# First loads in smaller pieces behind dummy matmuls, and state-space batches with their small products regrouped

**Profiler page.** How to read it: one execution, slowest core, us unless ns; L and a number is a source line. 1 busy time by engine, 2 the same in 40 slices (tenths; PEclk the granted TensorE clock), 3 DMA queues, 4 the chain that set the end, 5 groups by cost and what they waited for, 6 DMA issues and landing times.

```text
span 3034.8 us, 41372 instructions
## 1 busy us (share of the span) xinstructions
PE 3010.3 (99%) x15348; PEld 2529.5 (83%) x15348; DVE 2269.9 (75%) x2837; ACT 1244.0 (41%) x1593; POOL 361.8 (12%) x524
## 2 busy tenths in 40 slices
PE   8999999999999999999999999999999999999998
PEld 7888887888888888888888788888888888888887
DVE  6766646868887666777765788888888888888875
ACT  5233352213234333444442454444444444344433
POOL 0211100111110111001000200000000000011123
PEclk9999999999999999999999999999999999999999
DMA  5444353876765444344342256666666666588774
GB/s 189 145 129 138 121 205 119 329 272 220 269 231 197 167 166 166 125 160 165 126 153 97 111 177 180 177 176 180 173 173 171 169 174 180 184 228 228 228 228 159
DMA packets 120797, 544.95 MB, mean 180 GB/s; under 512 B 22304, under 2 KB 22576, under 8 KB 80880
## 3 DMA queue, kind: packets, MB, share of 16 engines
q1 hardware_dynamic: 63856, 321.15, 29.7%
q0 software_dynamic: 53232, 195.38, 23.4%
q10 hardware_dynamic: 3600, 26.98, 2.3%
HBM read 434.13 MB, written 37.76 MB: 155 GB/s over the span
## 4 chain that ended last, share of the span: by engine, by line
PE 98%; DVE 2%; DMA 0%; ACT 0%; issue 0%; DVEq 0%; ACTq 0%
PE PS L1983 18%; PE PS L1539 16%; PE PS L1541 15%; PE PS L1540 15%; PE PS L1986 9%; PE PS L2052 3%; PE PS L2050 3%; PE PS L2053 3%; PE PS L2018 1%; PE PS L2019 1%; PE PS L2020 1%; PE PS L1852 1%; PE PS L1592 1%; PE PS L1594 1%; PE PS L1593 1%; PE PS L1840 1%
## 5 line engine op out<-in xcount | busy, mean ns | idle before, releaser
L1539 PE MATMUL PS<-XHL,WH 128*128 128x512 f32 x1952 | 765.5, 392 | 0.3 <-DVE BB L2550 0.2
L1541 PE MATMUL PS<-XHL,WL 128*128 128x512 f32 x1952 | 760.0, 389 | 0.0
L1540 PE MATMUL PS<-XHL,WH 128*128 128x512 f32 x1952 | 759.7, 389 | 0.0
L982 ACT ACTIVATE WH<-RAW 128x2048 fp32r<-128x2048 f32 x137 | 262.0, 1913 | 473.2 <-PE PS L1541 470.7
L1539 PEld LDWEIGHTS PS<-XHL,WH 128*128 128x128 f32 x1952 | 366.4, 188 | 82.5 <-issue 5.7
L1541 PEld LDWEIGHTS PS<-XHL,WL 128*128 128x128 f32 x1952 | 366.4, 188 | 76.8
L1540 PEld LDWEIGHTS PS<-XHL,WH 128*128 128x128 f32 x1952 | 366.6, 188 | 75.0 <-issue 0.2
L2069 DVE TENSOR_TENSOR WL<-RAW,WH 128x2048 fp32r<-128x2048 f32 x136 | 311.1, 2287 | 86.4 <-ACT WH L982 86.3
L1327 ACT ACTIVATE QH<-RAW 128x1024 fp32r<-128x1024 f32 x210 | 222.3, 1060 | 251.4 <-PE PS L1986 242.6
L1983 PE MATMUL PS<-XHL,QH 128*128 128x512 f32 x1008 | 316.6, 395 | 0.0
L2923 DVE TENSOR_TENSOR QL<-RAW,QH 128x1024 fp32r<-128x1024 f32 x210 | 256.6, 1223 | 58.2 <-ACT QH L1327 58.2
(11 more groups left out here) (442 smaller groups left out, 5268.5 us busy)
## 6 DMA issues: line engine op xcount, KB each, us to landing
RAW<-w_units_dram SPq DMA_DIRECT2D x228, 1024.0 KB, 4.8
ADA<-w_ada_dram POOLq DMA_DIRECT2D x112, 512.0 KB, 5.6
ADAQ<-w_ada_dram POOLq DMA_DIRECT2D x80, 512.0 KB, 5.5
A<-w_units_dram SPq DMA_DIRECT2D x32, 1024.0 KB, 7.9
SUM<-RAW POOLq DMA_DIRECT2D x42, 512.0 KB, 4.5
RAW<-SUM POOLq DMA_DIRECT2D x42, 512.0 KB, 4.5
FRAW<-f_dram SPq DMA_DIRECT2D x4, 2048.0 KB, 13.4
A<-A POOLq DMA_DIRECT2D x8, 1024.0 KB, 8.3
```

The costliest lines, as they stand in the source:

```text
L982: act.activation(WH[:, slot, :], RAW[:, slot, :], ACT.Copy).then_inc(hi_ready, 1)
L1539: pe.matmul(PS[:, bank, :], wh, rh[:, x, :], start=k == 0, stop=False)
L1540: pe.matmul(PS[:, bank, :], wh, rl[:, x, :], start=False, stop=False)
L1541: ins = pe.matmul(PS[:, bank, :], wl, rh[:, x, :], start=False, stop=k == n - 1)
```

**Timings so far.**

| what | value |
|---|---|
| time, median of 3 runs | 3036.13 us (3036.07 to 3036.3) |
| profiled execution | 3036.46 us, its span 3034.8 us |
| TensorE matmul busy | 3010.3 us (99%) |
| VectorE busy | 2269.9 us (75%) |
| ScalarE busy | 1244.0 us (41%) |
| chain that ended last | TensorE 98%, VectorE 2% |
| TensorE waits in the first 600 us | one, 9.2 us, for the first x tile |

**Task.**

```python
def first_block(...):
    hn = rmsnorm(h, norm_gain[i])
    proj = hn @ w_in[i]                      # 2048 -> 4096
    ...
    yb = ssm_mixer(ssm_in, ...) * jax.nn.silu(ssm_gate)
    h = h + jnp.concatenate([ya, yb], axis=-1) @ w_out[i]
    ...

def ssm_mixer(...):                          # 64 groups of 16 channels, 64 complex states each
    ...
    bu_re = jnp.einsum('blgc,gnc->blgn', u32, bb_re)
    bu_im = jnp.einsum('blgc,gnc->blgn', u32, bb_im)
    ...
    _, _, s_re, s_im = lax.associative_scan(
        _scan_combine, (a_re_t, a_im_t, bu_re, bu_im), axis=1)
    y = (jnp.einsum('blgn,gcn->blgc', s_re, c_re.astype(f32))
         - jnp.einsum('blgn,gcn->blgc', s_im, c_im.astype(f32))
         + d_skip.astype(f32).reshape(N_SSM_GROUPS, SSM_GROUP) * u32)
    ...
```

**Modification.** At the start: x is loaded in seven pieces instead of five (the first two are one tile each) and each of the first two units in three pieces instead of two (a quarter, a quarter, a half); the order of loads, copies and subtractions is changed accordingly; ScalarE at first loads only the gains that it needs; GpSimd's first loads wait for the last piece of x; six matmuls on a zeroed tile run on TensorE ahead of the first pair. In the batches: `kernels` multiplies with 128 columns of the drive rows and fills 128 PSUM partitions, of which the first 16 are read as before; `tokens_turned` runs two units later than before, directly ahead of `readout`, and its source has a tile of its own; VectorE does `scan` ahead of the low part of the next unit's weights. A few semaphores are merged.

```diff
-X_LOADS = [(0, 2), (2, 4), (4, 8), (8, 12), (12, 16)]
+X_LOADS = [(0, 1), (1, 2), (2, 4), (4, 6), (6, 8), (8, 12), (12, 16)]
+PIECES = [0, 4 * P, 8 * P, 16 * P]
+WARM = 6
...
-    YS = at("YS", 60 * K, [P, S])
+    YS7 = at("YS7", 60 * K, [P, S])
...
+    YS = [at("YS", S0 + 45600, [P, S])] * (MIX_TILES - 1) + [YS7]
...
 # SyncE
+            x_load(0)
             first_load(0, 0)
-            x_load(0)
             x_load(1)
+            x_load(2)
+            first_load(1, 0)
             first_load(0, 1)
-            first_load(1, 0)
-            x_load(2)
-            first_load(1, 1)
             x_load(3)
             x_load(4)
+            first_load(1, 1)
+            first_load(0, 2)
+            x_load(5)
+            x_load(6)
+            first_load(1, 2)
...
             def scan_swapped(t):
                 sp.wait_ge(r_ready, t + 1)
-                if t >= 1:
-                    sp.wait_ge(yt_done, t)
...
 # GpSimd
-            gp.wait_ge(x_loaded[0], 16)
+            gp.wait_ge(x_loaded[6], 16)
             gp.dma_start(CON[:, :], con_d).then_inc(con_loaded, 16)
...
 # ScalarE
-            act.dma_start(VEC[:, :], vec_d).then_inc(vec_loaded, 16)
-            first_hi(0, 0)
+            act.dma_start(VEC[:, V_G1:V_G1 + DT], vec_d[:, V_G1:V_G1 + DT]).then_inc(vec_loaded, 16)
             act.wait_ge(vec_loaded, 16)
             x_hi(0)
+            first_hi(0, 0)
             x_hi(1)
+            x_hi(2)
+            first_hi(1, 0)
             first_hi(0, 1)
...
             x_square(0)
+            input_hi(2)
             x_square(1)
             x_square(2)
-            input_hi(2)
+            input_hi(3)
             x_square(3)
-            input_hi(3)
...
 # TensorE
             def first_pair():
+                pe.wait_ge(out_read, READ0)
+                for _ in range(WARM):
+                    pe.matmul(PS[:, 7, 0:2 * P], TMP[:, 0:P], TMP[:, 0:2 * P], start=True, stop=True,
+                              skip_group_check=True)
                 for u, c in ((0, 0), (1, 0), (0, 1), (1, 1), (0, 2), (0, 3), (1, 2), (1, 3)):
                     if c == 0:
                         pe.wait_ge(half_lo, u + 1)
+                    if c == 1:
+                        pe.wait_ge(half_lo, u + 3)
...
             def kernels(t):
...
+                drive_rows = BF[:, :, :].rearrange("p a n -> p (a n)")
                 for g in range(BG):
                     c = SSM_C * g
-                    ins = pe.matmul(PS[0:16, 2 + g // 4, g % 4 * P:(g % 4 + 1) * P], BF[:, 0, c:c + SSM_C],
+                    ins = pe.matmul(PS[:, 2 + g // 4, g % 4 * P:(g % 4 + 1) * P], drive_rows[:, c:c + P],
                                     H[:, t % 2, g, 0:P], start=True, stop=True)
...
+                if 12 <= n <= 27 and n % 3 == 0:
+                    tokens_turned((n - 12) // 3)
                 if 9 <= n <= 27 and n % 3 == 0:
                     readout((n - 9) // 3)
...
-                if 10 <= n <= 28 and n % 3 == 1:
-                    tokens_turned((n - 10) // 3)
                 if n == 29:
+                    tokens_turned(6)
                     readout(7)
...
 # VectorE
+            v.memset(TMP[:, 0:2 * P], 0.0)
             v.drain().then_inc(out_read, READ0)
...
+                t = scan_batch(n)
+                if t is not None:
+                    scan(t)
                 if n >= 3:
                     prep_lo(n + 1, (n + 1) % 2)
...
-                t = scan_batch(n)
                 if t is not None:
-                    scan(t)
                     carried(t)
```

More of the change, by code:

```diff
@@ L105 @@
 LAG = 1
+PRM_ROPE = 4
 U_LAST, O_LAST = U_QKV + 42, O_QKV + 42
@@ L386, in build @@
         half_hi, half_lo, half_used = sem("half_hi"), sem("half_lo"), sem("half_used")
+        quarter_loaded = [sem("quarter_loaded0"), sem("quarter_loaded1")]
         x_loaded = [sem(f"x_loaded{n}") for n in range(len(X_LOADS))]
@@ L405, in build @@
         sig_ready, sig_used, ple_loaded = sem("sig_ready"), sem("sig_used"), sem("ple_loaded")
-        saved, misc_loaded, rope_v, rope_a, lam_v, lam_a = (
-            sem(n) for n in ("saved", "misc_loaded", "rope_v", "rope_a", "lam_v", "lam_a"))
+        saved, misc_loaded = sem("saved"), sem("misc_loaded")
         rope_ready, vt_ready, vtr_done, vs_ready, qk_done = (
@@ L440, in _, with first_load @@
         def _(sp):
[L441 to L446, removed]
+            def first_load(n, k):
+                sem = (quarter_loaded, half_loaded, raw_loaded)[k][n]
+                sp.dma_start(RAW[:, n, PIECES[k]:PIECES[k + 1]], w_units[n, :, PIECES[k]:PIECES[k + 1]])\
                   .then_inc(sem, 16)
@@ L1061, in token_copy, with first_hi @@
                 act.wait_ge(y_done, t + 1)
-                act.activation(YS[:, :].rearrange("p (j g c) -> p g j c", j=CQ, g=4),
+                act.activation(YS[t][:, :].rearrange("p (j g c) -> p g j c", j=CQ, g=4),
                                PS[:, 7, :].rearrange("p (g j c) -> p g j c", j=CQ, g=4), ACT.Copy)\
                    .then_inc(ys_ready, 1)
[L1066 to L1070, removed]
+            def first_hi(n, k):
+                act.wait_ge((quarter_loaded, half_loaded, raw_loaded)[k][n], 16)
+                part = slice(PIECES[k], PIECES[k + 1])
+                act.activation(WH[:, n, part], RAW[:, n, part], ACT.Copy)\
+                   .then_inc((half_hi, half_hi, hi_ready)[k], 1)
             def x_hi(n):
@@ L1080, in x_square @@
                    .then_inc(sq_ready, 1)
-            act.dma_start(VEC[:, :], vec_d).then_inc(vec_loaded, 16)
-            first_hi(0, 0)
+            act.dma_start(VEC[:, V_G1:V_G1 + DT], vec_d[:, V_G1:V_G1 + DT]).then_inc(vec_loaded, 16)
             act.wait_ge(vec_loaded, 16)
             x_hi(0)
+            first_hi(0, 0)
             x_hi(1)
+            x_hi(2)
+            first_hi(1, 0)
             first_hi(0, 1)
-            first_hi(1, 0)
-            x_hi(2)
-            first_hi(1, 1)
             x_hi(3)
             x_hi(4)
+            first_hi(1, 1)
+            first_hi(0, 2)
+            x_hi(5)
+            x_hi(6)
+            first_hi(1, 2)
+            act.dma_start(VEC[:, V_G1 + DT:V_W], vec_d[:, V_G1 + DT:V_W]).then_inc(vec_loaded, 16)
             x_square(0)
+            input_hi(2)
             x_square(1)
             x_square(2)
-            input_hi(2)
+            input_hi(3)
             x_square(3)
-            input_hi(3)
+            act.wait_ge(vec_loaded, 32)
             rms_sqrt(act, 1, 1.0 / D)
@@ L1196, in rope_sines @@
             def rope_sines(k):
-                act.wait_ge(rope_v, k + 1)
+                act.wait_ge(prm_v, PRM_ROPE + k + 1)
                 act.activation(RT[:, 3 + 2 * k, :], RT[:, 1, :], ACT.Sin)
-                act.activation(RT[:, 2 + 2 * k, :], RT[:, 1, :], ACT.Sin, scale=0.5).then_inc(rope_a, 1)
+                act.activation(RT[:, 2 + 2 * k, :], RT[:, 1, :], ACT.Sin, scale=0.5).then_inc(prm_a, 1)
             for n in range(DT):
@@ L1205, in _ @@
                 if n == 6:
-                    act.wait_ge(lam_v, 1)
-                    act.activation(SM1[:, 18:20], SM1[:, 16:18], ACT.Exp).then_inc(lam_a, 1)
-                    act.wait_ge(rope_v, 3)
+                    act.wait_ge(prm_v, PRM_ROPE + 4)
+                    act.activation(SM1[:, 18:20], SM1[:, 16:18], ACT.Exp).then_inc(prm_a, 1)
+                    act.wait_ge(prm_v, PRM_ROPE + 3)
                     act.dma_start(rope_d, RT[:, 2:6, :]).then_inc(rope_saved, 16)
@@ L1601, in third @@
             def third(n, o, p, bank, x0):
-                pe.wait_ge(half_lo, 2 + p)
+                pe.wait_ge(half_lo, 4 + p)
                 pe.wait_ge(out_read, READ0 + o - 3)
@@ L1668, in kernels @@
                     pe.wait_ge(ks_ready, t)
-                if t >= 2:
-                    pe.wait_ge(y_read, t - 1)
+                if t >= 3:
+                    pe.wait_ge(y_read, t - 2)
+                drive_rows = BF[:, :, :].rearrange("p a n -> p (a n)")
                 for g in range(BG):
                     c = SSM_C * g
-                    ins = pe.matmul(PS[0:16, 2 + g // 4, g % 4 * P:(g % 4 + 1) * P], BF[:, 0, c:c + SSM_C],
+                    ins = pe.matmul(PS[:, 2 + g // 4, g % 4 * P:(g % 4 + 1) * P], drive_rows[:, c:c + P],
                                     H[:, t % 2, g, 0:P], start=True, stop=True)
@@ L1720, in tokens_turned @@
                 pe.wait_ge(ys_ready, t + 1)
-                pe.wait_ge(ks_ready, min(t + 2, MIX_TILES))
+                pe.wait_ge(ks_ready, min(t + 3, MIX_TILES))
+                if t >= 1:
+                    pe.wait_ge(y_read, t)
                 for j in range(CQ):
@@ L1724, in tokens_turned @@
                         ins = pe.matmul(PS[64 * par:64 * par + 64, 2, NCH * j:NCH * j + NCH],
-                                        YS[:, 64 * j:64 * j + 64], IDENT[:, 64 * par:64 * par + 64],
+                                        YS[t][:, 64 * j:64 * j + 64], IDENT[:, 64 * par:64 * par + 64],
```

(47 more changed lines are left out.)

**Predicted.** The prediction took TensorE to bound the kernel (99% of the span): 3036.1 us less 3.3 for the start and 1.7 for the batches gives 3031.1 us, range 3029.0 to 3033.4.

**Outcome.** The kernel now needs 1.4% more time.

The changed kernel takes 3078.95 us (median of 6 runs, 3076.04 to 3082.98) against 3036.22 us before: 1.0141 times as long, 95% interval 1.0128 to 1.0154. The prediction had 3031.1 us and at most 3033.4.

What follows compares the result with a forecast made beforehand.

Steps and rivals of the forecast that it cites:

- the early scan: VectorE's scan ahead of the low part: TensorE doesn't wait there, so worth nothing and, with slack, costing nothing.
- wider weight loads: Impulse products load 128 columns, not 16: if unhidden, 0.106 us for each of 128 records, 13.6 us; any slower kernel: 0.02.
- the start: Before the third unit: first matmul at 7.5 us instead of 9.25 (1.75 us), dummy products 2.4 us, less stalls: 3.3 us gained.
- Stalls: Short TensorE waits in the first pair, as data come no sooner: 0.8 us taken off the gain.
- the slow first stretch: First twelve matmuls, 5.25 us against 2.82 for the next twelve: dummy products should use it up, worth 2.4 us.
- Had the clock fallen back: Case that the clock falls back in the pause before the first real matmul: about 3033 us.
- the regrouped products: Small products in the batches: one change of form fewer for seven token turns and eight impulse groups, about 0.11 us each: 1.7 us.

**Why the prediction was wrong.**

**The main cause.** Moving the scan ahead of the next unit's low part made the swap (the two transfers of 128 KB that exchange the halves of the scan's result) land behind a 1 MB weight load on SyncE's queue: 5.6 us to landing instead of 2.2, after an issue that already came some 2 us later. TensorE then waited for the carried states, which need the swapped result, in each of the eight batches, 30.6 us in all. With that move alone, the kernel before took 3085.71 us instead of 3036.15. With the move kept and the swap issued ahead of the load, the changed kernel took 3028.9 us; with the swap issued as late as in the changed kernel but ahead of the load, 3032.16 us. So the place behind the weights makes 46.8 us of the loss. The order of two instructions on SyncE is worth 50 us.

**The step that failed.** The prediction said of the early scan: it "lies on VectorE, which TensorE doesn't wait for there; it is worth nothing and, with slack, costs nothing". That TensorE showed no wait was taken for slack, and the slack wasn't read. The trace of before had it: in the batch that was followed, the carried states were ready at 253.07 us and used at 254.27, a margin of 1.2 us. The chain to them also ran through another engine's queue. SyncE issues two swaps in a batch, first of the states and then of the scan's result, and loads weights between them; this load waits for the very low part that the scan now overtakes. So the scan finished only 0.56 us sooner, counted from the start of the unit (5.96 against 6.52 us), because VectorE sat 5.18 us until the first swap had landed, a time that it had spent on the low part before. The second swap was issued 2.0 us later and took 3.3 us longer until VectorE could use it: states 5.3 us later, against a margin of 1.2, or 1.9 in the new order of products. The prediction's strongest way to a slower kernel was another one, wider weight loads, and it gave any slower kernel a chance of 0.02.

**The clock made it dearer.** Behind each of the eight waits, of 3.1 to 4.4 us, TensorE's granted clock stood at half (1.2 GHz) for some microseconds, where it had been full (2.4 GHz). Behind one of them ten matmuls took 4.36 us (180.11 to 184.47) at a granted clock of 0.51; ten behind a readout took 2.40 us at 1.00 before (255.24 to 257.64). The two stretches (in the order of the busy times above; the granted clock is the third value from the end):

```profile
180.11:184.47 4.36, 4.36 (x12) 3.46 (x11) 4.19 (x4) 0.60 (x1) 0.03 (x1) 0.51 0.85 248
...
255.24:257.64 2.40, 2.40 (x13) 1.99 (x11) 2.25 (x1) 0.72 (x2) 0.29 (x1) 1.00 0.65 219
```

From the third unit to the one behind the last readout, the changed kernel takes 414.76 us, and the one with the scan put back behind the low part 367.36 (31.13 to 398.49). Of these 47.4 us the waits are 30.6; the other 16.8 lie behind them, most of it matmuls at half speed: the second halves of the readouts took 14.1 us in all, where eight of the 0.97 us of before are 7.8, and the products behind them, up to the last readout, took 8.9 us longer than as many at full speed. The Trainium skill, "TensorE: Matmul & The Clock Gate", part 1, describes such a gate, half rate by default and released by activity. This trace has both rates, 0.43 and 0.23 us from one 512-column matmul to the next.

**What held: the start.** A first matmul at 7.5 us and 3.3 us gained were forecast; it came at 7.29, and the third unit began 3.11 us sooner. The six dummy matmuls ran from 1.36 to 6.85 us, and the full pace outlasted pauses of 0.4 and 0.3 us: the real matmuls that didn't wait stood 0.23 us apart from the second one on. Stalls took 1.5 us and not the 0.8 that the prediction allowed: 96 matmuls needed 23.24 us (7.29 to 30.53), and at the pace of 72 before (16.32 us, 17.32 to 33.64) they need 21.76. So part of the close agreement is luck: a start 0.2 us earlier than forecast and larger stalls offset each other, and in three more kernels with the same start the third unit began between 30.56 and 31.13 us. The prediction read the slow first stretch of the kernel before as a lower granted clock. Its rows show only the pace, and the granted clock's column reads 1.00 there too (9.25 to 14.50 us). That the clock was at its lower level is inferred from the pace, 0.43 us, which is that of the matmuls at a granted clock of half in the changed kernel. Had the clock fallen back, the prediction's own terms would have given 3033.5 us, just over its range, and not "about 3033".

**What held in kind, mis-sized: the regrouped products.** The prediction's sum had 1.7 us, as 0.11 us for each of 15 dropped changes of form (neighbouring products that differ in the columns of their weights). With the scan put back behind the low part, the stretch of the batches takes 367.36 us instead of 371.75, so 4.4 us. Three groups per batch got faster, not two (the transposes, the token turn with the readout, and the states with the impulse products), and each by 0.16 to 0.18 us, which makes about 4.1 of the 4.4. The 0.11 was too small because the two sets of eight transposes behind it, of 0.96 and 0.85 us, differ in more than the products that follow. The set of 0.96 us stands behind an ordinary unit, the set of 0.85 us behind a readout with 64 columns:

```profile
376.61 1.04 PE L1714 MATMUL PS<-H,SV 128*64 128x128 f32 x16
```

Between two ordinary units eight transposes take 0.79 us (261.49 to 262.28 with the scan put back), so the step to the products that follow is 0.17 us. That the other 0.06 us comes from the readout ahead was not tested by itself.

That impulse products loading 128 columns would each cost another 0.106 us, the rival that the prediction named, did not happen: sixteen took 1.76 us (274.99 to 276.75) after 1.85 before (281.16 to 283.01). Its price of 13.6 us, put on top of the 3031.1 us forecast, adds up to 3044.7 us, and not to the 3044 given.

**What the early scan itself is worth.** With the swap in front of the load, the kernel takes 3028.9 us with the early scan and 3029.48 without. The difference of 0.6 us lies before the batches, where neither edit acts (third unit at 30.56 and 31.13 us); the batches take 367.35 and 367.36 us. "Worth nothing" was right of the scan, and wrong of what it dragged along.

**What to carry to other kernels.**

An engine that shows no wait has not thereby shown slack: read when its operand became ready and when it was used, and price a reordering against that margin. When an instruction is moved on one engine, follow its semaphores through the queue that issues the next transfer: a small urgent transfer that sits in program order behind a large one inherits both the large one's wait and its bytes. A transfer on the critical chain belongs ahead of the bulk load, which here could be issued later without any new wait of TensorE.

**What the runs showed of the hardware.**

- A swap of two halves of 128 KB, issued directly behind a 1 MB load on the same queue, took 5.6 us to land (median); issued 3.5 us behind the load, or ahead of it, 2.2 us.
- With the swap issued after the low part but ahead of the load, waits of up to 0.8 us left TensorE's granted clock at 1.00 in every 50 us stretch of the batches, and in the kernel before waits of up to 1.7 us left it at 1.00 from 1000 to 2000 us. With waits of 3.1 to 4.4 us it fell to half, and 512-column matmuls behind them ran 0.43 us apart. How many did so varied, from about ten (behind the waits that ended at 178.21 and 362.60) to none (410.04, where eight transposes took the slow stretch, in 1.37 us and not 0.79).
- Float32 products with 128 weight columns in place of 16 took no longer (1.76 us for sixteen with 128 moving columns, after 1.85).
- Matmuls on a zeroed tile brought TensorE to its full pace as well as real ones: behind 5.49 us of them and a pause of 0.44 us, the first real matmul was followed at 0.33 us and then at 0.23 us. Before, the first twelve real ones took 5.25 us, 0.43 us apart but for the first step.
